# A first weight chunk split inside the attention, with the softmax buffers placed around it

## What was changed

The softmax's two buffers are no longer at fixed places: each attention takes the chunk buffers one and two after that of the first weight chunk of the coming merge (each of four units of 512 elements). With `merge_next`, ScalarE splits the high half of that chunk in the second but last step over pairs, and VectorE the low half after its last normalising. TensorE signals the end of the phase but does not wait for the other engines there. The two neighbourhood attentions get the moved buffers alone.

```diff
--- before.py
+++ after.py
@@ -351,8 +351,6 @@
         COS, SIN = ROPE[0:MLA_QK, 0:S], ROPE[0:MLA_QK, S:2 * S]
         ROT = ROPE[0:MLA_QK, 2 * S:2 * S + MLA_QK]
         KR_AT = ROPE[0:MLA_ROPE, 2 * S + MLA_QK:2 * S + 2 * MLA_QK]
-        PROB = SCR[:, 0:N_P * 520].rearrange("p (b n) -> p b n", b=N_P)
-        PT = SCR[:, N_P * 520:N_P * 520 + N_P * 512].rearrange("p (b n) -> p b n", b=N_P)
         EPS_COL = VEC[:, 0:1]
         NM, SUM, RIN, MX, ESINK = (SM[:, 8 * i:8 * i + N_STAT] for i in range(5))
 
@@ -573,6 +571,15 @@
         def bank_of(name):
             return PS[:, plan.tile_at[name] % ACC, :]
 
+        def softmax_buffers(L):
+
+            i = [b for b, *_ in plan.chunks].index(plan.block_at[f"w_{L}gate000"])
+            return [SCR[:, at:at + 2 * CHUNK].rearrange("p (b n) -> p b n", b=N_P)
+                    for at in (2 * CHUNK * ((i + 1) % BUFS), 2 * CHUNK * ((i + 2) % BUFS))]
+
+        def first_chunk(L):
+            return [b for b, *_ in plan.chunks].index(plan.block_at[f"w_{L}gate000"]) + 1
+
         def score_bank(u):
             return PS[:, u % 4, :]
 
@@ -784,6 +791,11 @@
                 for e in ("act", "dve"):
                     pe.wait_ge(phase[e], ph[0])
 
+            def end_phase():
+
+                ph[0] += 1
+                pe.drain().then_inc(phase["pe"], 1)
+
             def open_tile(name):
 
                 n = plan.tile_at[name]
@@ -909,7 +921,8 @@
                     pe.matmul(bank[:, :], BLK, SQ[:, c["hn"] % 2, :], start=True, stop=True).then_inc(tile_ready, 1)
                     c["hn"] += 1
 
-            def attention(units):
+            def attention(units, L, merge_next=False):
+                PROB, PT = softmax_buffers(L)
 
                 u0, n_pairs = c["unit"], len(units) // 2
                 p0 = u0 // 2
@@ -1037,8 +1050,8 @@
                 pe.wait_ge(varsq, j + 1)
                 pe.matmul(bank, ONES, SQ[:, j, :], start=True, stop=True).then_inc(tile_ready, 1)
             next_phase()
-            attention(swa_units())
-            next_phase()
+            attention(swa_units(), "A", True)
+            end_phase()
             merge("A", 2, S)
             project_out("A", S)
             norm_tail("n_ffn", ns(S, NS2), S)
@@ -1250,7 +1263,7 @@
                     mm.then_inc(tile_ready, 1)
                 next_phase()
                 pe.wait_ge((bias_loaded, bias1_loaded)[l], 16)
-                attention(na_units(l))
+                attention(na_units(l), L)
                 next_phase()
 
                 Wq, Wk = weights(L + "uq"), weights(L + "ukv")
@@ -1286,8 +1299,8 @@
                               Wk[:, 0, MLA_H * MLA_QK:MLA_H * MLA_QK + 512], start=True, stop=True
                               ).then_inc(tile_ready, 1)
                 next_phase()
-                attention(mla_units(l))
-                next_phase()
+                attention(mla_units(l), L, True)
+                end_phase()
                 merge(L, 3, T)
                 project_out(L, T)
                 if l == 0:
@@ -1424,6 +1438,8 @@
                         if p + 1 < n_pairs:
                             expo(u + 2)
                         copy_turned(u)
+                    if merge_next and p == n_pairs - 2:
+                        split(f"{L}gate000", first_chunk(L))
                     if p:
                         store(p - 1)
                 store(n_pairs - 1)
@@ -1845,6 +1862,8 @@
                         maxima(u + 2)
                         maxima(u + 3)
                     normalise(u + 1)
+                if merge_next:
+                    split(f"{L}gate000", first_chunk(L))
 
             def merge(L, ys, Y, T):
                 n = len(ys)
```

## The program it belongs to

```python
def dense_attention(q, k, v):
...
        s = jnp.einsum('bhqd,bhkd->bhqk', q_blk, k).astype(jnp.float32) * scale
        p = jax.nn.softmax(s, axis=-1).astype(v.dtype)
        return jnp.einsum('bhqk,bhkd->bhqd', p, v)
...
def merge_branches(y_na, y_gm, y_mla, gate_logits, na_w_o, gm_w_o, mla_w_o, w_out):
    g = jax.nn.sigmoid(gate_logits).reshape(gate_logits.shape[:-1] + (N_BRANCHES, D_MODEL))
    y = g[..., 0, :] * (y_na @ na_w_o) + g[..., 1, :] * (y_gm @ gm_w_o) + g[..., 2, :] * (y_mla @ mla_w_o)
    return y @ w_out
```

## The kernel as it stood

| what | value |
|---|---|
| time, median of 3 runs | 2077.05 us (2075.29 to 2080.42) |
| time of the profiled execution | 2075.14 us, its span 2073.3 us |
| TensorE (PE) busy | 1925.1 us, 93% of the span |
| VectorE (DVE) busy | 1205.1 us, 58% |
| ScalarE (ACT) busy | 907.8 us, 44% |
| chain that ended last | PE 77%, DVE 9%, DMA 7%, ACT 4%, issue 3% |
| all waits of PE L818 for the low half of a chunk (DVE CR L1747) | 14.1 us in 6 waits |
| of these, first tile of the merge of B0, longest wait | 3.1 us |
| merge A: last attention matmul ends, first merge matmul starts | 145.10 us, 148.60 us |
| chain from 895 to 1120 us (B0) | PE L818 to L820 86%, DMA LC<-in_w_mod 4.0%, DVE JUNK L2043 2.7% |

### One profiled run, no edit

One profiled execution on the slowest core, in us unless ns is written; L12 is line 12 of the kernel. 1 busy time (PEld: TensorE's weight loads), 2 busy tenths in 40 slices (PEclk: granted clock), 3 DMA queues, 4 the chain that ended last, 5 costly groups with the idle time before them and its releaser, 6 DMA issues.

```text
span 2073.3 us, 29240 instructions
## 1 busy us (share of the span) xinstructions
PE 1925.1 (93%) x11486; PEld 1519.6 (73%) x11486; DVE 1205.1 (58%) x2107; ACT 907.8 (44%) x1549; POOL 104.5 (5%) x157
## 2 busy tenths in 40 slices
PE   7979889888799999999999999999989898999999
PEld 6849755444677754578887788888777546999999
DVE  4757643221843357749886766666753476566665
ACT  5454322112653556753233532322364566445553
POOL 0000012121000000001000000000000000000000
PEclk9989989999899989999999999999999999999999
DMA  7616679999532100126552544456533002555553
GB/s 269 217 46 203 214 300 387 402 403 397 167 122 82 49 1 21 62 82 204 186 199 82 173 151 144 155 190 203 183 122 110 21 26 77 183 163 154 182 184 132
DMA packets 210392, 344.68 MB, mean 166 GB/s; under 512 B 13712, under 2 KB 157328, under 8 KB 209360
## 3 DMA queue, kind: packets, MB, share of 16 engines
q1 hardware_dynamic: 187888, 283.01, 39.7%
q0 software_dynamic: 22224, 59.02, 8.2%
q10 hardware_dynamic: 144, 0.79, 0.1%
HBM read 392.04 MB, written 1.05 MB: 190 GB/s over the span
## 4 chain that ended last, share of the span: by engine, by line
PE 77%; DVE 9%; DMA 7%; ACT 4%; issue 3%; SPq 0%; DVEq 0%; ACTq 0%
PE PS L818 19%; PE PS L819 19%; PE PS L820 19%; PE PS L924 3%; DMA A<-in_w_exp 3%; PE PS L1115 2%; PE PS L940 2%; PE PS L952 2%; DVE JUNK L2043 2%; ACT CR L1346 1%; DVE CR L1747 1%; PE PS L930 1%; PE PS L1152 1%; PE PS L1098 1%; PE PS L1276 1%
## 5 line engine op out<-in xcount | busy, mean ns | idle before, releaser
L1747 DVE TENSOR_TENSOR CR<-ring,CR 128x1024 fp32r<-128x1024 f32 x328 | 400.0, 1222 | 349.7 <-ACT CR L1346 339.6
L818 PE MATMUL PS<-HX,CR 128*128 128x256 f32 (+1 forms) x1496 | 506.5, 339 | 37.9 <-DVE HX L1796 15.5
L819 PE MATMUL PS<-HX,CR 128*128 128x256 f32 (+1 forms) x1496 | 496.8, 332 | 0.0
L820 PE MATMUL PS<-HX,CR 128*128 128x256 f32 (+1 forms) x1496 | 496.3, 332 | 0.0
L1346 ACT ACTIVATE CR<-ring 128x1024 fp32r<-128x1024 f32 x328 | 343.8, 1050 | 268.8 <-PE PS L820 267.0
L818 PEld LDWEIGHTS PS<-HX,CR 128*128 128x128 f32 x1496 | 289.1, 193 | 75.3 <-issue 47.6
L818 PE MATMUL PS<-AR,CR 128*128 128x256 f32 (+1 forms) x960 | 319.9, 333 | 9.0 <-DVE AR L1856 9.0
L819 PE MATMUL PS<-AR,CR 128*128 128x256 f32 (+1 forms) x960 | 318.9, 332 | 0.0
L820 PE MATMUL PS<-AR,CR 128*128 128x256 f32 (+1 forms) x960 | 318.6, 332 | 0.0
L819 PEld LDWEIGHTS PS<-HX,CR 128*128 128x128 f32 x1496 | 289.3, 193 | 29.4 <-issue 4.6
L820 PEld LDWEIGHTS PS<-HX,CR 128*128 128x128 f32 x1496 | 289.4, 193 | 25.6
(11 more groups left out here) (268 smaller groups left out, 2501.0 us busy)
## 6 DMA issues: line engine op xcount, KB each, us to landing
ring<-in_w_in SPq DMA_DIRECT2D x66, 1024.0 KB, 5.3
ring<-in_ffn_w SPq DMA_DIRECT2D x64, 1024.0 KB, 5.3
LC<-in_w_mod POOLq DMA_DIRECT2D x48, 512.0 KB, 4.4
BR<-in_w_mod POOLq DMA_DIRECT2D x48, 512.0 KB, 3.6
A<-in_w_exp SPq DMA_DIRECT2D x12, 1536.0 KB
ring<-in_w_exp SPq DMA_DIRECT2D x12, 1536.0 KB
SCR<-in_w_exp SPq DMA_DIRECT2D x12, 1536.0 KB
HXW<-in_w_exp SPq DMA_DIRECT2D x12, 1536.0 KB
```

The source lines that it names most:

```text
L818: pe.matmul(bank, wh, xh, start=start, stop=False)
L819: pe.matmul(bank, wh, xl, start=False, stop=False)
L820: return pe.matmul(bank, wl, xh, start=False, stop=stop)
L1747: dve.tensor_tensor(lo, src, hi, ALU.subtract).then_inc(lo_done, 1)
```

## Forecast, written ahead of the run

TensorE was taken to wait on a serial hand-over ahead of three merges: 8.1 us for the gaps, less 2 us given back, plus 2 us of clock, made 8.1 us, so 2069.0 us, range 2064.0 to 2074.5 us.

## On the chip

The edit saved 0.64% of the run time.

The kernel after took 2062.89 us (median of 4 runs, 2062.34 to 2067.11), the kernel before 2076.21 us beside it (4 runs): 13.3 us faster, ratio 0.9936 with a 95% interval of 0.9917 to 0.9956. That is outside the predicted range of 2064.0 to 2074.5 us, on the fast side.

The account below looks back on a forecast made before the run.

Parts of the forecast that it names:

- The gaps: Ahead of the three merges: moving the first chunk's split off TensorE's path wins about 2.7 us each, 8.1 us in all.
- The loss assumed for the extra copy on ScalarE: Before the last pair's two copies: a 1.07 us copy meets 0.58 us of ScalarE idle time, losing 0.5 us per attention.
- the forecast's strongest counter-case: All three attentions: extra copy delays last pair fully; first merge and layer 0 give gains back; about 2079 us.
- The clock: First merge and layer 0: slow-clock spells after idle gaps partly vanish, giving 2 us back.
- two spells at the 1.2 GHz level: Just after the gaps of the first merge and layer 0: clock at 0.50, costing about 1.5 and 2.5 us.
- The half: Share of the two slow-clock spells' cost expected back because the change removes the idle stretch before them: 2 us.
- Time given back behind VectorE: First merge and layer 0: VectorE's other work still starts at the phase wait, so 2 us is taken off.

## Looking back

### Why the prediction missed on size, and was right on mechanism

The main cause of the 13.3 us: TensorE no longer stands idle ahead of the three merges (A in the first block, B0 and B1 in the two layers behind it), and where the idle time had been followed by a fall of its clock, that fall is gone too. The gaps were 3.52, 3.13 and 3.13 us and are 0.27, 0.26 and 0.27 us. With a gap of 3.0 to 3.4 us put back by a wait, and all else of the change kept, the kernel took 2077.06 us against 2075.87 us for the kernel before: the whole gain was gone.

- **The gaps, forecast 2.7 us each and 8.1 us together: right.** By the start times of the same matmuls in both traces they gave 3.0, 2.4 and 2.7 us, together 8.1 us. The loss assumed for the extra copy on ScalarE, 0.5 us for each attention, was 0.24, 0.44 and 0.19 us, and nowhere the full length of the copy, as the forecast's strongest counter-case had it. The change in the last layer alone, where no fall of the clock is involved, gave 2.7 us (1.0 to 4.6).
- **The clock, forecast 2 us: this step failed.** The forecast priced two spells at the 1.2 GHz level (granted clock 0.50), behind the gaps of merges A and B0, at 4 us together, and said that half of that would come back. The price was right: they measure 1.3 us in merge A and 2.8 us in B0, where products of 512 columns now start 0.23 us apart instead of 0.43. The half, for which it gave no reason, was wrong: all 4.1 us came back. A third fall, near 1100 us at the output product of B0, was not seen beforehand, and its going was worth another 1.6 us. Together that is 5.7 us instead of 2. Without the missing 3.7 us the time would have been some 2066.6 us, inside the range; so they are the reason why it fell below.
- **That the clock falls because of the gap was an argument from order in time; it is shown now** for the two falls at the merges. Filling the gap of the kernel before with matmuls that nobody reads, with nothing saved and the merge starting no sooner, made both falls go: 1.5 and 2.8 us in its trace, and a time of 2073.12 against 2075.87 us (2.7 us by the ratio, 0.6 to 4.8). The Trainium skill, "TensorE: Matmul & The Clock Gate", section "What's actually happening", says that the gate follows how busy the engine has recently been; by that rule the filled gap should keep the clock up, and the trace agrees, with 1.00 behind it instead of 0.50.
- **Time given back behind VectorE, forecast 2 us: 1.9 us, right in size.** In merge A TensorE waits 0.15 us for its second chunk and 0.42 us for its fourth, 0.9 us in all by the start times, as ScalarE and VectorE still begin their own work at the phase wait. At the end of merge B0 the chain runs through VectorE's last gate products, and 1.0 us is lost there.
- **What did not matter.** The moved softmax buffers alone: 2076.44 against 2075.87 us. TensorE skipping its wait for the other engines: with the wait put back the kernel took 2062.73 us, against 2062.89 us for the change, since the wait leaves 0.41 instead of 0.27 us of idle time at each merge once the chunk is ready.

The rest of the surprise is small and has no single cause: between the places named the traces drift by 0.8 us in favour of the change.

The change in layer B0 alone gave 4.8 us (2.9 to 6.4), against 2.7 us (1.0 to 4.6) for the last layer with a gap of the same length. The intervals overlap, but the traces place the difference: 2.75 us are won inside B0's first tile, where the clock had been low, and 1.6 us at the third fall.

Left open: the cause of the third fall. It was absent in the three kernels where merge B0 started early (the change, the change with the phase wait, B0 alone), and present in the five others (before, the moved buffers alone, the gap filled, the gap put back, the last layer alone). The waits just ahead of it don't decide it. TensorE waits twice for VectorE there, in the kernel before, where the clock then fell:

```profile
1095.91 0.50 PE L818 MATMUL PS<-AR,CR 128*128 128x512 f32 x1 [0.81 <-DVE AR L1856]
1097.96 0.50 PE L818 MATMUL PS<-AR,CR 128*128 128x512 f32 x1 [1.08 <-DVE AR L1856]
```

and in the kernel after, where it held at 1.00 behind a longer first wait:

```profile
1093.76 0.50 PE L830 MATMUL PS<-AR,CR 128*128 128x512 f32 x1 [1.82 <-DVE AR L1875]
1095.81 0.50 PE L830 MATMUL PS<-AR,CR 128*128 128x512 f32 x1 [1.07 <-DVE AR L1875]
```

With one profiled execution for each kernel, it isn't settled whether the early start of B0 removes this fall or whether it comes and goes from run to run. So of the 5.7 us, 4.1 us are shown to come from the gaps, and 1.6 us only go along with the early start.

### What to carry to other kernels

Price an idle gap of TensorE by looking at the granted clock just behind it: here gaps of the same 3.13 us were worth 2.7 us where the clock held (the last merge) and 5.2 us where it fell (merge B0). If the first operands of a phase can be made during the last one, in a buffer that is free then, TensorE crosses the border in 0.3 us; the barrier itself was cheap here, 0.41 us of idle time instead of 0.27. Where a gap can't be closed, matmuls that nobody reads keep the clock up through it, and that gave 2.7 us here (0.6 to 4.8) without saving any wait.

### What the runs showed of the hardware

A gap of this length is not enough for a fall. Ahead of the last merge TensorE stood 3.13 us, and the clock held in the kernel before, in the one with moved buffers and in the one with the change in B0 alone, and again with 3.03 us in the kernel with the gap put back. Ahead of merge B0 gaps of the same 3.13 and 3.03 us had the clock at 0.50 behind them. What makes the difference is not shown. From the windows of before:

```profile
1740.00:1745.00 5.00, 2.30 (x36) 1.89 (x34) 0.94 (x1) 3.77 (x7) 0.00 (x0) 1.00 0.00 0
1745.00:1748.00 3.00, 2.57 (x21) 2.60 (x22) 2.88 (x4) 2.41 (x3) 0.00 (x0) 1.00 0.16 24
```

The Trainium skill, "TensorE: Matmul & The Clock Gate", section "HAM oscillation — how this bites in real kernels", describes waits that leave the engine idle long enough that the next piece of work begins at the low clock. In the trace of before merge B0 begins like that (0.50). In merge A the clock falls only 1.3 us after the first matmul, with products of 256 columns 0.12 us apart ahead of the fall and 0.21 us behind it. The last merge runs at 1.00 throughout its start.
